# Ten hi/lo splits for the last projection: from GpSimd to ScalarE and VectorE, inside attention

## The edit

The ten halves are no longer split by GpSimd. ScalarE makes the "hi" of one half in each of steps 57, 65, 73, 81, 89, 97, 105 and 113, and in steps 121 and 125; VectorE makes its "lo" two steps later, after the pieces of that step. The order of the halves stays. ScalarE's wait for the stores of the tiles whose memory the "hi" parts take over moves from step 128 to step 56. The semaphores are renumbered to one count for all blocks.

```diff
-    def early_split(self, pool, n):
-        if n < 2:
-            pool.wait_ge(self.w_in[0], 16)
-            hi, lo, raw = [tile[:, 0, self.rows[n]] for tile in (self.w_hi, self.w_lo, self.w)]
-        else:
-            k, c = divmod(n - 2, 2)
-            pool.wait_ge(self.gated, n - 1)
-            hi, lo, raw = [tile[:, self.halves[c]] for tile in (self.gate_hi[k], self.gate_lo[:, k], self.gate[:, k])]
-        self.nc.gpsimd.tensor_copy(hi, raw).then_inc(self.cast, 1)
-        pool.wait_ge(self.cast, n + 1)
-        self.nc.gpsimd.tensor_tensor(lo, raw, f32(hi), ALU.subtract).then_inc(self.early_done, 1)
-
...
         if k == 0 and c == 0:
-            if m:
-                pe.wait_ge(self.w_done, 2 * m)
-            else:
-                pe.wait_ge(self.early_done, 2)
+            pe.wait_ge(self.w_done, 2 * m + 2)
...
-        if m == 0 and k < NK // 2:
-            pe.wait_ge(self.early_done, 2 * k + c + 3)
-        elif m == 0:
-            pe.wait_ge(self.a_done, 2 * (k - NK // 2) + c + 1)
+        if m == 0:
+            pe.wait_ge(self.a_done, 2 * k + c + 1)
...
-    SPLIT_HEAD, SPLITS = 9, 2
+    EARLY = ("w", 0), ("g", 0), ("g", 1), ("g", 2), ("g", 3)
+    SPLIT_STEP = N - 9 * NT
+
+    def early_split(n):
+
+        step = n - SPLIT_STEP
+        if 0 <= step < 8 * NT and step % NT == 1:
+            return EARLY[step // (2 * NT)] + (step // NT % 2,)
+        if n in (N - 7, N - 3):
+            return EARLY[-1] + ((n - N + 7) // 4,)
+        return None
...
-            if n == N:
+            if n == SPLIT_STEP:
                 act.wait_ge(y_low, LATE_LOW)
                 act.wait_ge(y_low_late, UNITS - LATE_LOW)
                 for slot in range(YSLOTS):
...
                 for c in range(2):
                     out.gate_high(act, 4, c)
+            if early_split(n):
+                kind, m, c = early_split(n)
+                (out.weight_high if kind == "w" else out.gate_high)(act, m, c)
...
             if n in (N, N + 1):
                 for c in range(2):
                     out.gate_low(dve, n - N + 4, c)
+            if early_split(n - 2):
+                kind, m, c = early_split(n - 2)
+                (out.weight_low if kind == "w" else out.gate_low)(dve, m, c)
...
-            if h == SPLIT_HEAD:
-                pool.wait_ge(y_low, LATE_LOW)
-                pool.wait_ge(y_low_late, UNITS - LATE_LOW)
-                for slot in range(YSLOTS):
-                    pool.wait_ge(y_stored[slot], 16 * len(range(slot, UNITS, YSLOTS)))
-            if SPLIT_HEAD <= h < SPLIT_HEAD + 5:
-                for n in range(SPLITS):
-                    out.early_split(pool, SPLITS * (h - SPLIT_HEAD) + n)
```

More of the change, by code:

```diff
@@ L278, in front @@
     evacuated, lat_out = joint.evacuated, sem("lat_out")
-    filled, shaped, counted = sem("filled"), sem("shaped"), sem("counted")
+    filled, shaped, warmed, counted = sem("filled"), sem("shaped"), sem("warmed"), sem("counted")
     gamma_in, small = sem("gamma_in"), sem("small")
@@ L522, in scalar @@
         act.wait_ge(filled, 2)
-        nc.scalar.activation(warm[:], ones[:, :NT], ACT.Copy)
+        nc.scalar.activation(warm[:], ones[:, :NT], ACT.Copy).then_inc(warmed, 1)
         def first_high(j, ks):
@@ L1337, in __init__ @@
         self.a_high, self.a_done = sem("a_high"), sem("a_done")
-        self.cast, self.early_done = sem("cast"), sem("early_done")
         self.projected, self.added = sem("projected"), sem("added")
@@ L1378, in weight_low @@
         ks = self.rows[c]
-        dve.wait_ge(self.w_high, 2 * (m - 1) + c + 1)
+        dve.wait_ge(self.w_high, 2 * m + c + 1)
         self.nc.vector.tensor_tensor(self.w_lo[:, m, ks], self.w[:, m, ks], f32(self.w_hi[:, m, ks]),
@@ L1389, in gate_low @@
         cols = self.halves[c]
-        dve.wait_ge(self.a_high, 2 * (k - NK // 2) + c + 1)
+        dve.wait_ge(self.a_high, 2 * k + c + 1)
         self.nc.vector.tensor_tensor(self.gate_lo[:, k, cols], self.gate[:, k, cols], f32(self.gate_hi[k][:, cols]),
@@ L1508, in heads_and_attention @@
     o_turned, gated, mask_set = sem("o_turned"), out.gated, sem("mask_set")
+    warmed = sem("warmed")
     QUAD = 4
@@ L1757, in scalar @@
         act.wait_ge(joint.proj_ready, joint.tiles)
-        nc.scalar.activation(warm[:], rms_qkv[:, 0], ACT.Exp, scale=0.0)
+        nc.scalar.activation(warm[:], rms_qkv[:, 0], ACT.Exp, scale=0.0).then_inc(warmed, 1)
         for u in range(UNITS):
```

## The computation

```python
def odd_layer(x, cos, sin, norm_g, w_in, q_lat_g, w_uq, kv_lat_g, w_ukv,
              q_head_g, k_head_g, w_out):
    ...
    o = causal_attention(q, k, v)            # softmax(q k^T * scale) v, 128-query blocks
    return x + (o * jax.nn.silu(z)) @ w_out
```

## Where the time went without the edit

| | |
|---|---|
| median of 3 runs | 1009.88 us (1009.61 to 1010.52) |
| the profiled execution, its time / its span | 1009.88 us / 1008.1 us |
| busy TensorE, share of the span | 982.8 us, 97% |
| busy VectorE | 696.7 us, 69% |
| busy ScalarE | 518.8 us, 51% |
| busy GpSimd | 278.2 us, 28% |
| chain that ended last, by engine | TensorE 76%, VectorE 15%, GpSimd 3%, ScalarE 2% |
| granted TensorE clock, mean | 0.997 |

### Its profile

One profiled execution on the slowest core, in us unless ns is written; L12 is line 12 of the kernel. 1 busy time (PEld: TensorE's weight loads), 2 busy tenths in 40 slices (PEclk: granted clock), 3 DMA queues, 4 the chain that ended last, 5 costly groups with the idle time before them and its releaser, 6 DMA issues.

```text
span 1008.1 us, 15745 instructions
## 1 busy us (share of the span) xinstructions
PE 982.8 (97%) x5899; PEld 763.5 (76%) x5899; DVE 696.7 (69%) x1243; ACT 518.8 (51%) x972; POOL 278.2 (28%) x354
## 2 busy tenths in 40 slices
PE   6999899999999999999999999999999999999998
PEld 4888444444688888888888999996777787777887
DVE  5688789999843443312443699998999999997311
ACT  6344544434432323222243667867999999998000
POOL 0002242232000001100001467875863325561000
PEclk9999999999999999999999999999999999999999
DMA  9120421111153342212112164567487556440322
GB/s 291 21 79 22 105 75 51 42 43 42 43 187 125 125 147 78 74 45 61 35 28 79 35 211 139 209 181 209 106 204 170 121 124 119 106 105 2 106 92 73
DMA packets 166316, 103.65 MB, mean 103 GB/s; under 512 B 76256, under 2 KB 150496, under 8 KB 165984
## 3 DMA queue, kind: packets, MB, share of 16 engines
q1 hardware_dynamic: 159168, 102.25, 35.9%
q10 hardware_dynamic: 7072, 0.39, 0.5%
HBM read 56.48 MB, written 29.36 MB: 85 GB/s over the span
## 4 chain that ended last, share of the span: by engine, by line
PE 76%; DVE 15%; POOL 3%; issue 2%; ACT 2%; DMA 1%; SPq 0%; DVEq 0%; POOLq 0%; ACTq 0%
PE banks L106 22%; PE banks L108 21%; PE banks L107 21%; PE banks L2060 6%; PE banks L2078 3%; PE banks L2079 1%; DVE heads_probs_big L1867 1%; DVE heads_y L1858 1%; POOL heads_prod L1966 1%; DVE heads_x L1853 1%; DVE heads_x L1854 1%; DVE heads_ss L1900 1%; DMA front_w<-in_w_in_ab 1%; DVE front_set_b L880 1%; DVE heads_pt_lo L1875 1%
## 5 line engine op out<-in xcount | busy, mean ns | idle before, releaser
L106 PE MATMUL banks<-front_act_hi,front_w_hi 128*128 128x512 f32 x368 | 147.1, 400 | 9.8 <-DVE front_w_lo L746 9.8
L107 PE MATMUL banks<-front_act_lo,front_w_hi 128*128 128x512 f32 x368 | 144.8, 393 | 0.0
L108 PE MATMUL banks<-front_act_hi,front_w_lo 128*128 128x512 f32 x368 | 144.7, 393 | 0.0
L1875 DVE TENSOR_TENSOR heads_pt_lo<-banks,heads_pt_hi 128x512 f16<-128x512 f32 (+2 forms) x192 | 102.1, 554 | 11.3 <-ACT heads_pt_hi L1747 6.6
L1747 ACT ACTIVATE heads_pt_hi<-banks 128x512 f16<-128x512 f32 (+2 forms) x192 | 88.7, 486 | 11.0 <-PE banks L2060 10.9
L106 PEld LDWEIGHTS banks<-front_act_hi,front_w_hi 128*128 128x128 f32 x368 | 70.1, 191 | 26.2 <-issue 8.4
L107 PEld LDWEIGHTS banks<-front_act_lo,front_w_hi 128*128 128x128 f32 x368 | 70.3, 191 | 14.8 <-issue 0.5
L108 PEld LDWEIGHTS banks<-front_act_hi,front_w_lo 128*128 128x128 f32 x368 | 70.1, 190 | 14.9
L2078 PE MATMUL banks<-heads_v,heads_pt_hi 128*128 128x128 f16 x576 | 74.6, 220 | 0.0
L1867 DVE CUSTOM_DVE_ANT_0 heads_probs_big<-banks,heads_mask,score_scale 128x1024 f32<-128x1024 f32 (+1 forms) x64 | 68.6, 1073 | 3.8 <-PE banks L108 2.8
L2060 PE MATMUL banks<-ident,heads_probs_big 128*128 128x128 f32 x416 | 69.4, 280 | 1.1 <-ACT heads_probs_big L1738 1.0
(11 more groups left out here) (350 smaller groups left out, 2624.2 us busy)
## 6 DMA issues: line engine op xcount, KB each, us to landing
qk_scratch<-heads_y SPq DMA_DIRECT2D x22, 512.0 KB, 3.8
front_w<-in_w_in_c SPq DMA_DIRECT2D x17, 512.0 KB, 3.9
front_x<-in_x_t SPq DMA_DIRECT2D x16, 512.0 KB, 5.8
front_raw<-in_w_in_ab SPq DMA_DIRECT2D x14, 512.0 KB, 5.2
qk_scratch<-heads_last_y SPq DMA_DIRECT2D x10, 512.0 KB, 3.5
front_w<-in_w_out_ab SPq DMA_DIRECT2D x8, 512.0 KB, 4.2
x_scratch<-front_x SPq DMA_DIRECT2D x8, 512.0 KB, 3.9
v_scratch<-heads_v SPq DMA_DIRECT2D x32, 128.0 KB, 3.0
```

What stands on the lines that cost most here:

```text
L106: nc.tensor.matmul(out, w_hi, a_hi, start=first, stop=False, skip_group_check=resumed)
L107: nc.tensor.matmul(out, w_hi, a_lo, start=False, stop=False, skip_group_check=resumed)
L108: return nc.tensor.matmul(out, w_lo, a_hi, start=False, stop=last, skip_group_check=resumed)
L1875: nc.vector.tensor_tensor(pt_lo[:, q % PIECES, :width], t_ps[:, banks[("piece", n, k)] % 3, :width], pt_hi[:, q % PIECES, :width], ALU.sub ...
```

## Forecast, written ahead of the run

It took TensorE (busy 117.86 of 120 us in attention's second half) with VectorE and ScalarE almost level; about 0.25 us left of each of ten insertions gave 1009.9 + 2.4 = 1012.3 us, range 1009.7 to 1015.8.

## On the chip

The edit cost 0.98% of the run time.

| | before | after |
|---|---|---|
| median | 1010.27 us (1009.61 to 1012.5, 6 runs) | 1019.47 us (1019.14 to 1022.65, 6 runs) |
| profiled execution, its time / its span | 1009.88 / 1008.1 us | 1022.53 / 1020.7 us |
| busy VectorE, ScalarE, GpSimd | 696.7, 518.8, 278.2 us | 700.4, 523.9, 260.1 us |
| chain, by engine | TensorE 76%, VectorE 15%, ScalarE 2% | TensorE 81%, VectorE 8%, ScalarE 5% |

The kernel became slower: ratio 1.0098, 95% interval 1.0087 to 1.011, or 9.2 us by the medians.

A forecast was written before the change was run, and what follows sets the result against it.

The forecast's parts named there:

- the period: Second half of attention: the chain repeats exactly every two heads, after 27.69 us, so a head takes 13.85 us.
- what GpSimd's splits are worth: Second half of attention: GpSimd's ten splits are off the path, so taking them away gives nothing back.
- the direction and the lengths: Slower, chance 0.54; per head one 0.62 us copy on ScalarE and one 0.685 us subtraction on VectorE.
- two thirds are absorbed by idle time: Per head in attention: VectorE's 0.92 us idle absorbs two thirds of its added time, leaving about 0.25 us per insertion.
- the bound of the worst case: At worst all ten VectorE subtractions show, 6.85 us, giving 1016.7 us.
- the delay shows at the turn: Every two heads the chain passes through VectorE's 1.28 us maximum; a late VectorE shows there.
- The rival: In attention TensorE alone sets the pace, its two-tile lead swallows each 0.685 us delay: 1009.9 us; chance of the same 0.40.

## Looking back

### Why the prediction was wrong

**The cause of the 9.2 us.** In attention TensorE, ScalarE and VectorE hand each piece on in a closed ring, each engine in a fixed order: TensorE transposes a piece, ScalarE takes its rounded part ("hi"), VectorE the rest ("lo"), and TensorE's scores come back through VectorE's maximum and ScalarE's exponential. At the two places where the change puts its copy and its subtraction there is almost no slack. ScalarE's copy comes right ahead of a "hi" that VectorE used to take up 0.04 us after ending its previous instruction; it delays that "hi" by 0.52 us, and VectorE waits 0.55 us. VectorE's subtraction, two steps later, comes right ahead of a maximum and delays it by 0.58 us; ScalarE and TensorE now wait 0.69 and 0.32 us for it. Of these 1.10 us the rest of the head makes up about 0.1, so each head of the stretch became 0.99 us longer (15.61 and 14.06 us in place of 14.62 and 13.07). The chain of waits says the same: at this place it lay on TensorE before, and with the change it runs through the copy (0.52 us) and the subtraction (0.66 us). The stretch from the last 1024-wide maximum ahead of the additions to the output projection took 126.47 us before. It grew by 4.65 us with the copies alone on ScalarE, by 4.35 us with the subtractions alone on VectorE and clear of GpSimd's work, and by 9.1 us with both: both are paid nearly in full, one after the other.

**Right: the period, and what GpSimd's splits are worth.** The prediction read that two heads take exactly 27.69 us and said that taking the splits from GpSimd gives nothing back. A head of the kernel before took 13.07 us with two of these splits in it and without any; they were free where they were.

**Right: the direction and the lengths.** It foresaw slower, with a 0.62 us copy and a 0.685 us subtraction; the medians are 0.624 and 0.672 us.

**Wrong: that two thirds are absorbed by idle time.** This is the step that failed. The prediction held the idle time of a head (0.92 us on VectorE, 1.32 us on ScalarE, averages of the stretch) against the additions, took two thirds of VectorE's for absorbed, and left 0.25 us of each head's pair; 0.99 us was left. ScalarE's copies, held against its 1.32 us, it left out of the sum; alone they cost 4.65 us. An average of idle time says nothing about a place. The same ten copies on the same engine cost 4.65 us at the places of the change and nothing measurable in attention (126.43 us against 126.47) when two at a time stood where ScalarE waits 0.83 us for TensorE, once in two heads. The average also hid that a head without a turn (the transposes of a finished pair of heads, which come every second head) left ScalarE only 0.49 us (13.07 less 12.58). And much of the idle time is not spare at all: it is the ring's own waiting, and grows when the ring gets longer. With the change VectorE idles more in two heads (29.67 less 27.01, 2.66 us) than before (27.69 less 25.90, 1.79 us), with more work to do.

**Wrong: the bound of the worst case.** It counted the ten subtractions alone, 6.85 us, and gave no reason for leaving out ScalarE's copies. They sit in other steps of the ring, two steps ahead of their subtractions, and so add. In the same step one hides the other: with the first eight subtractions delayed to eight steps behind their copies, so that VectorE subtracts one half while ScalarE copies the next, a pair cost 0.52 us, as much as a copy alone, and the stretch grew by 5.2 us in place of 9.1.

**Wrong: that the delay shows at the turn.** The prediction looked for a late VectorE in the chain's step through the 1.28 us maximum, once in two heads. The heads with and without a turn grew alike, by 0.99 us.

**The rival, TensorE alone sets the pace and its lead of two tiles swallows the delays,** was right about the pace before the change and wrong about the lead. In the two heads from 816.41 us the chain of the kernel before left TensorE only for the 1.28 us maximum and a 0.61 us "lo" behind it, and TensorE was shown busy for 27.26 of 27.69 us. But the lead swallowed only about 0.1 us of a head's 1.10: TensorE's busy time hardly grew (27.83 us, with modelled ends) while the two heads grew by 1.98 us, and the pace passed to the chain through ScalarE and VectorE.

### What to carry to other kernels

Where several in-order engines pass pieces round a ring, price an added instruction by the wait at its place in the order: read in the timeline what the next instruction of that engine releases, and how long that receiver had been ready. Here the receivers were ready within 0.1 us, and nearly the whole step was paid, whatever the engine's idle share. Put the work where the engine waits, or let two engines' additions fall into the same wait. TensorE, which set the pace before, lost it to a chain that was only about 0.1 us behind. Work on the engine off the ring was free here until it met another engine's instruction, so look also for what will run beside a moved instruction.

### What the runs showed of the hardware that was not expected

A 128x512 subtraction on VectorE with both inputs in SBUF took 1.65 us when it began 0.06 us after a 1.15 us subtraction on GpSimd, and 0.66 us when GpSimd's ran elsewhere: it seems to stand still until GpSimd is done (833.23 + 1.15 = 834.38, and VectorE's next instruction starts at 834.86, 0.48 us later). So the kernel with only the subtractions on VectorE took 1022.79 us, more than the whole change; with GpSimd's subtraction moved half a head earlier VectorE's took 0.66 us again, and a head grew by 0.47 us in place of 1.45. The Trainium skill, "SBUF — State Buffer", section "Who interferes with whom", says that a VectorE instruction with two SBUF inputs contends with a GpSimd instruction that reads SBUF, that the port pair they share is an exclusive lock, and that the order of issue decides who is blocked; the trace agrees, with 1.65 against 0.66 us. VectorE's "lo" of a piece, one of whose inputs is in PSUM, ran beside GpSimd's splits in the kernel before without changing the 13.07 us of a head.
